# Fixing where TensorE's operands start in SBUF: 256-column slices 1024 bytes apart, at 64 modulo 256 bytes, weights at 128

## The diff under test

The base of the weights' buffers is moved to 128 modulo 256 bytes. A unit is 4096 bytes long and a block of 128 weights 512 bytes, so all of them lie at that phase; spare places in the arena are moved to the same phase. The activations of stages with 256 columns get views of their own, 256 columns (1024 bytes) from slice to slice, with the base at 64 modulo 256 bytes. Stages with 272 columns keep the pitch of 1088 bytes. Instructions, their order and their shapes stay.

```diff
+ROW = 256
+PHASE, WPHASE = 64, 128
...
         self.K, self.units = K, []
+        K.at += (WPHASE - K.at) % ROW
         self.raw, at = K.place("raw", NRAW * UNIT)
...
         h, at = self.place("hT_hi", 8 * T3)
-        self.Hf, self.H = p3(h[:, :], 8), p3(self.alias("hh", at, 8 * T3)[:, :], 8)
-        l, at = self.place("hT_lo", 8 * T3)
-        self.Lf, self.L = p3(l[:, :], 8), p3(self.alias("hl", at, 8 * T3)[:, :], 8)
-        self.HL = (self.H, self.L)
+        l, lat = self.place("hT_lo", 8 * T3)
+        self.Hf, self.Lf = p3(h[:, :], 8), p3(l[:, :], 8)
+        self.X = {T: [self.even(f"h{n}{T}", a, 8, T) for n, a in (("h", at), ("l", lat))] for T in (T1, T3)}
...
+    def even(self, name, at, k, T):
+
+        if T == T1:
+            at += (ROW + PHASE - at) % ROW
+        return p3(self.alias(name, at, k * T)[:, :], k)
+
+    def start(self, pos, phase):
+
+        return pos + (phase - self.Aat - 4 * pos) % ROW // 4
...
-            t = pe.mm3(ps[:, 0:T], K.W.col(u, k), [x[:, k, 0:T] for x in K.HL], k == 0, k == 7)
+            t = pe.mm3(ps[:, 0:T], K.W.col(u, k), [x[:, k, 0:T] for x in K.X[T]], k == 0, k == 7)
...
-        self.mT = [K.over("mT" + "hl"[i], 13312 + 2048 * i, 8, T1) for i in range(2)]
-        spare = [K.alias(f"mes{i}", K.Aat + 4 * (10240 + UNIT * i), UNIT)[:, :] for i in range(3)]
+        self.mT = [K.over("mT" + "hl"[i], K.start(13376, PHASE) + 2048 * i, 8, T1) for i in range(2)]
+        spare = [K.alias(f"mes{i}", K.Aat + 4 * (K.start(10240, WPHASE) + UNIT * i), UNIT)[:, :] for i in range(3)]
...
-        k.hf = (k.over("hfh", 0, NF, T3), k.over("hfl", NF * T3, NF, T3))
-        k.spare = [k.alias(f"spare{i}", k.Aat + 4 * (2 * NF * T3 + UNIT * i), UNIT)[:, :] for i in range(3)]
+        k.hf = {T: [k.over(f"hf{n}{T}", k.start(NF * T3 * i, PHASE) if T == T1 else NF * T3 * i, NF, T)
+                    for i, n in enumerate("hl")] for T in (T1, T3)}
+        k.spare = [k.alias(f"spare{i}", k.Aat + 4 * (k.start(2 * NF * T3, WPHASE) + UNIT * i), UNIT)[:, :] for i in range(3)]
```

More of the change, by code:

```diff
@@ L293, in __init__ @@
         h, at = self.place("hT_hi", 8 * T3)
-        self.Hf, self.H = p3(h[:, :], 8), p3(self.alias("hh", at, 8 * T3)[:, :], 8)
-        l, at = self.place("hT_lo", 8 * T3)
-        self.Lf, self.L = p3(l[:, :], 8), p3(self.alias("hl", at, 8 * T3)[:, :], 8)
-        self.HL = (self.H, self.L)
+        l, lat = self.place("hT_lo", 8 * T3)
+        self.Hf, self.Lf = p3(h[:, :], 8), p3(l[:, :], 8)
+        self.X = {T: [self.even(f"h{n}{T}", a, 8, T) for n, a in (("h", at), ("l", lat))] for T in (T1, T3)}
         self.yT = p3(self.place("yT", 8 * T3)[0][:, :], 8)
         self.sq_, at = self.place("sq", 8 * T3)
-        self.sq, self.sqR = p3(self.sq_[:, :], 8), p3(self.alias("sqr", at, 8 * T3)[:, :], 8)
+        self.sq, self.sqR = p3(self.sq_[:, :], 8), {T: self.even(f"sqr{T}", at, 8, T) for T in (T1, T3)}
         self.rstd = p3(self.place("rstd", 3 * T3)[0][:, :], 3)
@@ L716, in high @@
         act.wait_ge(*self.prev.x(k))
-        act.act(self.K.H[:, k, 0:self.T], self.K.xT[:, k, 0:self.T], ACT.Copy, scale=self.gain(k)).then_inc(self.hh.h, 1)
+        act.act(self.K.X[self.T][0][:, k, 0:self.T], self.K.xT[:, k, 0:self.T], ACT.Copy, scale=self.gain(k)).then_inc(self.hh.h, 1)
     def square(self, act, k):
@@ L740, in low @@
         K, T = self.K, self.T
-        dve.stt(K.L[:, k, 0:T], K.xT[:, k, 0:T], self.gain(k), K.H[:, k, 0:T].bitcast(F32),
+        dve.stt(K.X[T][1][:, k, 0:T], K.xT[:, k, 0:T], self.gain(k), K.X[T][0][:, k, 0:T].bitcast(F32),
                 ALU.mult, ALU.subtract).then_inc(self.hl.h, 1)
@@ L807, in act @@
             act.wait_ge(*self.prev.x(k))
-            act.act(K.H[:, k, 0:T], K.xT[:, k, 0:T], ACT.Copy).then_inc(self.hh.h, 1)
+            act.act(K.X[T][0][:, k, 0:T], K.xT[:, k, 0:T], ACT.Copy).then_inc(self.hh.h, 1)
     def dve(self, dve):
@@ L818, in dve @@
             dve.wait_ge(*self.hh(k))
-            dve.tt(K.L[:, k, 0:T], K.xT[:, k, 0:T], K.H[:, k, 0:T].bitcast(F32),
+            dve.tt(K.X[T][1][:, k, 0:T], K.xT[:, k, 0:T], K.X[T][0][:, k, 0:T].bitcast(F32),
                    ALU.subtract).then_inc(self.hl.h, 1)
@@ L851, in act @@
             act.wait_ge(*self.wh(k))
-            act.act(K.H[:, k, 0:T], K.sq[:, k, 0:T], ACT.Copy).then_inc(self.hh.h, 1)
+            act.act(K.X[T][0][:, k, 0:T], K.sq[:, k, 0:T], ACT.Copy).then_inc(self.hh.h, 1)
     def dve(self, dve):
@@ L866, in dve @@
                 dve.wait_ge(*self.hh(k - 1))
-                dve.tt(K.L[:, k - 1, 0:T], K.sq[:, k - 1, 0:T], K.H[:, k - 1, 0:T].bitcast(F32),
+                dve.tt(K.X[T][1][:, k - 1, 0:T], K.sq[:, k - 1, 0:T], K.X[T][0][:, k - 1, 0:T].bitcast(F32),
                        ALU.subtract).then_inc(self.hl.h, 1)
@@ L941, in __init__ @@
             self.gsc = K.sig("gsc", NF)
-        self.down = Down(K, T, wd, K.hf, NF, self.hfl, lambda n: self.mul(NF - 4 + n // 2), K.spare)
+        self.down = Down(K, T, wd, K.hf[T], NF, self.hfl, lambda n: self.mul(NF - 4 + n // 2), K.spare)
         self.exit = exit_(self.down)
@@ L958, in firsts @@
                 hi, lo = K.W.col(u + i, k)
-                pe.mm(bank[:, 0:T], hi, K.H[:, k, 0:T], k == 0, False)
-                pe.mm(bank[:, 0:T], lo, K.H[:, k, 0:T], False, False)
+                pe.mm(bank[:, 0:T], hi, K.X[T][0][:, k, 0:T], k == 0, False)
+                pe.mm(bank[:, 0:T], lo, K.X[T][0][:, k, 0:T], False, False)
             pe.wait_ge(*self.entry.hl(k))
             for i, bank in enumerate(banks):
-                t = pe.mm(bank[:, 0:T], K.W.col(u + i, k)[0], K.L[:, k, 0:T], False, k == 7)
+                t = pe.mm(bank[:, 0:T], K.W.col(u + i, k)[0], K.X[T][1][:, k, 0:T], False, k == 7)
                 if k == 7:
@@ L982, in pe @@
             K.W.need(pe, self.u + i)
-            t = pe.mm3(K.ps[i][:, 0:T], K.W.col(self.u + i, k), [x[:, k, 0:T] for x in K.HL], k == 0, k == 7)
+            t = pe.mm3(K.ps[i][:, 0:T], K.W.col(self.u + i, k), [x[:, k, 0:T] for x in K.X[T]], k == 0, k == 7)
             if k == 7:
@@ L1029, in act @@
             act.wait_ge(*self.mul(j))
-            act.act(K.hf[0][:, j, 0:T], tmp, ACT.Copy).then_inc(self.hfh.h, 1)
+            act.act(K.hf[T][0][:, j, 0:T], tmp, ACT.Copy).then_inc(self.hfh.h, 1)
             W.hi(act, u + max(2 * j + 7, 9))
@@ L1053, in dve @@
             dve.wait_ge(*self.hfh(j))
-            dve.tt(K.hf[1][:, j, 0:T], tmp, K.hf[0][:, j, 0:T].bitcast(F32), ALU.subtract).then_inc(self.hfl.h, 1)
+            dve.tt(K.hf[T][1][:, j, 0:T], tmp, K.hf[T][0][:, j, 0:T].bitcast(F32), ALU.subtract).then_inc(self.hfl.h, 1)
             W.lo(dve, u + max(2 * j + 6, 8))
@@ L1158, in __init__ @@
         self.vc2 = buf(2 * 64, 2, 64)
-        spare = [K.alias(f"nsas{i}", K.Aat + 4 * (K.pos[0] + UNIT * i), UNIT)[:, :] for i in range(3)]
+        spare = [K.alias(f"nsas{i}", K.Aat + 4 * (K.start(K.pos[0], WPHASE) + UNIT * i), UNIT)[:, :] for i in range(3)]
         self.S = buf(16 * T1, 8, 2, T1)
@@ L1164, in __init__ @@
         self.PC = buf(16 * P, 2, 8, P)
-        self.mix = (K.sqR, K.over("nsal", K.pos[0], 8, T1))
-        buf(2048)
+        self.mix = (K.sqR[T1], K.over("nsal", K.start(K.pos[0], PHASE), 8, T1))
+        buf(2048 + ROW // 4)
         self.pg = Param(K, 0, (0, 192, 0, P, d["nsa_g"]))
@@ L1190, in pe @@
         K, W, ps, ev = self.K, self.K.W, self.K.ps, self.ev
-        src = K.HL
+        src = K.X[T1]
         self.entry.pe(pe)
@@ L1603, in __init__ @@
         W = 12288
-        self.xm = [K.HL, [K.over(f"xm{i}", W + 2048 * i, 8, T1) for i in range(2)], K.HL]
+        self.xm = [K.X[T1], [K.over(f"xm{i}", W + 2048 * i, 8, T1) for i in range(2)], K.X[T1]]
         self.sc = v3(W + 4096)
@@ L1645, in __init__ @@
         self.tb, self.th, self.tl = [sg("kb_" + x, 4) for x in ("tb", "th", "tl")]
-        spare = [K.alias(f"rws{i}", K.Aat + 4 * (2048 + UNIT * i), UNIT)[:, :] for i in range(3)]
-        self.down = Down(K, T1, "l1_w_o", K.HL, 8, lambda q: self.tl(q // 2), spare=spare)
+        spare = [K.alias(f"rws{i}", K.Aat + 4 * (K.start(2048, WPHASE) + UNIT * i), UNIT)[:, :] for i in range(3)]
+        self.down = Down(K, T1, "l1_w_o", K.X[T1], 8, lambda q: self.tl(q // 2), spare=spare)
         self.exit = exit_(self.down)
@@ L1995, in act_hop @@
             act.wait_ge(*self.tb(hg))
-            act.act(K.H[:, 2 * hg:2 * hg + 2, 0:T1], self.Sb(i, 0)[:, :].rearrange("p (q t) -> p q t", q=2),
+            act.act(K.X[T1][0][:, 2 * hg:2 * hg + 2, 0:T1], self.Sb(i, 0)[:, :].rearrange("p (q t) -> p q t", q=2),
                     ACT.Copy).then_inc(self.th.h, 1)
@@ L2175, in dve_hop @@
             dve.wait_ge(*self.th(hg))
-            dve.tt(K.L[:, 2 * hg:2 * hg + 2, 0:T1], self.Sb(i, 0)[:, :].rearrange("p (q t) -> p q t", q=2),
-                   K.H[:, 2 * hg:2 * hg + 2, 0:T1].bitcast(F32), ALU.subtract).then_inc(self.tl.h, 1)
```

(44 more changed lines are left out.)

## The computation

```python
    x = first_block(
        x, l0_ffn1_pre_g, l0_ffn1_post_g, l0_ffn1_w_gate, l0_ffn1_w_up, l0_ffn1_w_down,
...
        h = h + 0.5 * rmsnorm_3(swiglu(rmsnorm_3(h, g[0]), w_ffn_in[layer, 0], w_ffn_out[layer, 0]), g[1])
```

## Where the time went without the edit

| | |
|---|---|
| median of 3 runs | 3398.8 us (3395.87 to 3410.93) |
| span of the profiled execution | 3401.5 us |
| TensorE busy, matmuls / weight loads | 3265.4 us (96%) / 3136.6 us (92%) |
| VectorE, ScalarE, GpSimd busy | 52%, 45%, 27% of the span |
| mean busy share of the DMA engines | 42% |
| mean granted TensorE clock | 0.975 of full speed |
| chain of waits that ended last | PE 85%, DVE 7%, ACT 4% |

### Its profile

The page is one execution under the profiler, slowest core; times in us unless marked ns, Lnnn a source line. Parts: engine busy times, 40 slices in busy tenths (PEclk is TensorE's granted clock), DMA queues, the critical chain, the costliest instruction groups (busy, mean ns, idle before and its releaser), DMA issues.

```text
span 3401.5 us, 65089 instructions
## 1 busy us (share of the span) xinstructions
PE 3265.4 (96%) x27906; PEld 3136.6 (92%) x27906; DVE 1780.3 (52%) x3018; ACT 1514.1 (45%) x2528; POOL 910.9 (27%) x486
## 2 busy tenths in 40 slices
PE   8998999999899999998989999999999999999999
PEld 8997999997788999988978899999889999986998
DVE  5456555548664545356576444454535446445543
ACT  5444444544323544447454544444424435443442
POOL 3321232332343322322211222233113223221222
PEclk9999999999899999999999999999999999998999
DMA  6552354554202555543433445455324544530353
GB/s 224 186 171 78 137 186 168 186 174 155 69 3 87 185 174 179 186 139 114 154 106 115 134 150 176 145 177 175 110 69 142 174 162 154 175 131 26 134 175 114
DMA packets 133391, 484.61 MB, mean 142 GB/s; under 512 B 14959, under 2 KB 17151, under 8 KB 132399
## 3 DMA queue, kind: packets, MB, share of 16 engines
q1 hardware_dynamic: 131120, 470.25, 41.1%
q0 software_dynamic: 1984, 10.19, 0.9%
HBM read 479.34 MB, written 1.05 MB: 141 GB/s over the span
## 4 chain that ended last, share of the span: by engine, by line
PE 85%; DVE 7%; ACT 4%; issue 2%; POOL 1%; DMA 0%; SPq 0%; DVEq 0%; ACTq 0%; POOLq 0%
PE ps L182 84%; DVE lo L159 1%; ACT arena L179 1%; ACT hi L179 1%; PE ps L190 1%; DVE tmp L167 1%; DVE arena L159 1%; ACT L179 1%; DVE arena L167 1%; DVE yT L167 1%; POOL small L159 0%; ACT hh L179 0%; DVE xT L159 0%; DVE small L176 0%; POOL arena L159 0%
## 5 line engine op out<-in xcount | busy, mean ns | idle before, releaser
L182 PE MATMUL ps<-hh,lo 128*128 128x256 f32 (+1 forms) x4624 | 1313.2, 286 | 0.0
L182 PE MATMUL ps<-hh,hi 128*128 128x256 f32 (+1 forms) x4336 | 1240.9, 289 | 31.3 <-DVE hl L167 8.8
L182 PE MATMUL ps<-hl,hi 128*128 128x256 f32 (+1 forms) x4336 | 1197.2, 286 | 1.2 <-DVE hl L159 1.2
L159 POOL TENSOR_TENSOR lo<-raw,hi 128x1024 fp32r<-128x1024 f32 x271 | 689.4, 2544 | 1800.3 <-ACT hi L179 1800.1
L179 ACT ACTIVATE hi<-raw 128x1024 fp32r<-128x1024 f32 x814 | 852.2, 1051 | 440.6 <-PE ps L182 326.4
L159 DVE TENSOR_TENSOR lo<-raw,hi 128x1024 fp32r<-128x1024 f32 x543 | 700.1, 1293 | 551.8 <-ACT hi L179 531.4
L182 PEld LDWEIGHTS ps<-hh,lo 128*128 128x128 f32 x4624 | 884.8, 191 | 0.0
L182 PEld LDWEIGHTS ps<-hh,hi 128*128 128x128 f32 x4336 | 830.6, 192 | 43.6 <-ACT arena L179 12.4
L182 PEld LDWEIGHTS ps<-hl,hi 128*128 128x128 f32 x4336 | 809.1, 191 | 1.6 <-DVE hl L159 1.4
L182 PE MATMUL ps<-hfh,lo 128*128 128x256 f32 (+1 forms) x1760 | 499.0, 284 | 0.0
L182 PE MATMUL ps<-hfh,hi 128*128 128x256 f32 (+1 forms) x1520 | 430.8, 283 | 0.0
(11 more groups left out here) (366 smaller groups left out, 3939.6 us busy)
## 6 DMA issues: line engine op xcount, KB each, us to landing
raw<-in_l_ffn_w_gate SPq DMA_DIRECT2D x88, 512.0 KB, 3.5
raw<-in_l_ffn_w_up SPq DMA_DIRECT2D x88, 512.0 KB, 3.6
raw<-in_l_ffn_w_down SPq DMA_DIRECT2D x88, 512.0 KB, 3.5
raw<-in_g SPq DMA_DIRECT2D x88, 512.0 KB, 3.5
raw<-in_u SPq DMA_DIRECT2D x88, 512.0 KB, 3.5
raw<-in_d SPq DMA_DIRECT2D x88, 512.0 KB, 3.5
raw<-in_ffn_w_gate SPq DMA_DIRECT2D x44, 512.0 KB, 3.4
raw<-in_ffn_w_up SPq DMA_DIRECT2D x44, 512.0 KB, 3.5
```

What stands on the lines that cost most here:

```text
L159: return self.e.tensor_tensor(o, a, b, op)
L182: return self.e.matmul(o, a, b, start=first, stop=final, skip_group_check=loose)
```

## Expected

TensorE was taken to bound the kernel where the change acts; 0.1 to 0.6 ns on some 11,600 matmuls meant 1 to 7 us off 3398.8, so 3392 us was predicted, between 3376 and 3403.

## Timing with the edit

New time over old: 0.9878, so faster.

The changed kernel takes 3358.6 us (median of 4 runs, 3349.2 to 3361.1), the kernel before, measured with it, 3400.4 us (4 runs). The ratio is 0.9878 with an interval of 0.9858 to 0.9897: 1.2% faster, 42 us.

A forecast was written before the change was run, and what follows sets the result against it.

The forecast's parts named there:

- Where the time would move: Feed-forward stretch from 85 to 170 us: TensorE busy all 85.00 us, so only a shorter step between two matmuls shortens the end.
- Steps of 272 columns: Stages of 272 columns: they keep their pitch and gain nothing.
- some 11,600 matmuls: Matmuls that move: 8400 launches in three rows plus 3168 in the down projections of six feed-forward blocks.
- How much a step can shrink: Step between 256-column matmuls: 0.1 to 0.6 ns less per matmul, 1 to 7 us off 3398.8.
- three matmuls taking 0.35 or 0.36 us for each slice: Feed-forward, 99.72 to 107.89 us, step 118.4 ns: a dear phase would show every fourth slice, but hardly does.
- the projection of the memory tokens: From 1873.76 to 1883.30 us, slices 1024 bytes apart at one phase: 81 launches, 117.8 ns, as sample of the change.
- The bound on a larger gain: Moved matmuls, every slice at 0.35 us: 1.7 ns less each, 20 us, 3379 us; faster by over 0.5%: 0.22.
- The strongest way to a slower kernel: New fixed phase pair is the dear one, every slice 0.36 us: 19 us more, 3418 us; slower by over 0.5%: 0.08.

## Afterwards

### Why the prediction missed

**Where the time would move: right.** The prediction said that only TensorE's step between two matmuls counts, and that a shorter one goes straight into the end. The mean step fell by 4.15 ns; times the 12,960 matmuls of 256 columns that is 54 us, and the profiled span fell from 3401.5 to 3347.2 us. Steps of 272 columns stayed at 125.7 ns, as it said they would. The prediction counted some 11,600 matmuls as moved; 12,144 left the pitch of 1088 bytes, which is a small part of the miss.

**How much a step can shrink: wrong, and this is the step that failed.** It put 0.1 to 0.6 ns per matmul, 1 to 7 us; 4.15 ns was measured. Both readings under that term were faulty. (Its 117.9 ns for the stretch from 85 to 170 us also divides by two or three launches that were already in flight; without them it is 118.3, too little to matter.)

First, it concluded from three matmuls taking 0.35 or 0.36 us for each slice that the starting phase (the start modulo 256 bytes) does not matter. Those starts were rounded to 10 ns. At the trace's 1 ns the median over 237 units of the kernel before gives, for the four phases 192, 0, 64 and 128 in turn, 117 + 117 + 118 = 352, 115 + 121 + 119 = 355, 118 + 120 + 119 = 357 and 117 + 118 + 119 = 354 ns, the next four slices within 1 ns of that: a fixed pattern with single steps from 115 to 122 ns. Even the slice that starts at 64, the phase of the change, took 357 ns there, while with every slice at 64 three matmuls take 340 ns. Three launches on one slice are too few to show its price. The same trace has places with more: an output projection of a mixer runs 24 launches on one slice before it goes to the next. These are the first launches on the slices that start at 0, 64, 128 and 192 in the built program, and the first one behind them, with the weights of the 96 launches between at 128 (start, duration, operation):

```profile
1058.03 0.28 PE L182 MATMUL ps<-hh,hi 128*128 128x256 f32 x1
...
1060.87 0.28 PE L182 MATMUL ps<-hh,hi 128*128 128x256 f32 x1
...
1063.59 0.28 PE L182 MATMUL ps<-hh,hi 128*128 128x256 f32 x1
...
1066.45 0.28 PE L182 MATMUL ps<-hh,hi 128*128 128x256 f32 x1
...
1069.28 0.28 PE L182 MATMUL ps<-hh,rws 128*128 128x256 f32 x1
```

The 24 launches take 2.84, 2.72, 2.86 and 2.83 us: 118.3, 113.3, 119.2 and 117.9 ns each. The trace has 16 such groups of some 12 or 24 launches in the normed input's buffers at 64, and all 16 come down to 113.3 ns after the first five steps (13 of 16 in the kernel with the pitch put back); the 16 at 192 stay at 117.8, the 15 at 0 at 118.8, the 16 at 128 at 119.2 ns on average. So each phase has its price against weights at 128, and the better step could be read before the change. It shows where the phase stays for 12 launches or more. A gate or up projection gives a slice only three, and in the down projections the high and the low part of a slice lay 128 bytes apart modulo 256.

Second, it took a stretch that already had a constant pitch, the projection of the memory tokens at 117.8 ns, as the sample of what the change would give. That stretch had the moving operands 64 bytes above the weights' phase. Two kernels with this distance everywhere had the step of 113.3 ns in 1 of their 12 feed-forward blocks of 256 columns, and the projection ran in the slower of two steps. It is no evidence on the other: in the changed kernel the same projection still takes 117.8 ns, and the feed-forward blocks 113.3.

**The bound on a larger gain: wrong for the same reason.** The prediction took the best slice seen, 0.35 us for three matmuls, as the floor, 20 us in all, and a larger gain as something no row bore out. With constant addresses three take 340 ns, and the groups of 12 and 24 launches in the trace of the kernel before had shown it.

**The strongest way to a slower kernel: real, but not for this pair.** The prediction feared that the new fixed pair of phases would be a dear one. A fixed pair that is worse than the rotation exists. With the moving operands at 0 and the weights at 128 the step was 118.7 or 120.0 ns and the kernel took 3410.6 us against 3393.4, one run each.

**The main cause.** TensorE's stream of 256-column matmuls, each with its own weight load, has more than one steady rate. With slices 1088 bytes apart the phase changes after three launches at most in the main loops of the feed-forward blocks, before a steady rate is reached, and their gate and up projections run at 118.3 ns on average. With slices 1024 bytes apart and the moving operands 64 bytes below or above the weights' phase it locks, after a handful of matmuls, into 113.3 or 117.8 ns and keeps it for the 1,420 matmuls or more of a feed-forward block. Two things were needed. The constant pitch: with the pitch of 1088 put back alone the kernel took 3398.9 us, ratio 1.0003 (0.9990 to 1.0017). And the right side: with the same pitch but the moving operands at 192 it took 3390.1 us, ratio 0.9982 (0.9967 to 0.9996), with one of six feed-forward blocks at 113.3 ns, and with only the weights moved, to 0, 3397.6 us and none (one run). Shifting both by 64 kept four of six and 3368.5 us (one run). So neither operand's own phase decides; what fits all of these is where the two lie against each other, and it sets odds, not a certainty: two executions of the changed kernel had six and four blocks at 113.3 ns, 3347.2 and 3361.1 us of span.

The Trainium skill, "TensorE: Matmul & The Clock Gate", section "Step-by-step: what each phase is for", says that the moving operand and the weight load have read ports of their own, so that loading the next weights takes no read bandwidth from the running matmul. By that rule the weights' place should not touch the step. Here it does, and the measurement decides: moving the weights alone by 128 bytes took the mean step from 113.9 or 115.0 ns to 117.5 ns. The same page of the Trainium skill, section "Back-to-back issue gap", gives 262 cycles for an isolated matmul of 256 columns; the best steady step here was 272.

**What stays open.** Why the stream has these rates, and what at a block's entry tips it into one of them, was not shown: that the reads of the two operands get in each other's way fits the dependence on their distance, but no record in the trace shows such a stall. No kernel was run with a distance of 0 throughout; the groups of 12 and 24 launches at it in the trace before, 119.2 ns, suggest that it would be slow. Four of the five fixed pairs rest on a single profile each, three of them on a single run.

### What to carry to other kernels

When TensorE reads 100% busy, count its launches per microsecond and compare the step with the columns streamed: busy time and clock are blind to a loss of 12 cycles in 284. Keep the slices of moving operands at a pitch that does not change their start modulo 256 bytes, and try the distance to the weights' phase on the chip, since a bad constant distance was slower than a rotating one. Read steps at the trace's finest resolution and over many launches at one address, which the kernel at hand may already hold, and do not take one stretch at a steady rate for the only rate there is.

### What was unexpected in the hardware

The same instructions at the same addresses run at two exact steady rates, 113.33 and 117.78 ns (272 and 282.7 cycles at 2.4 GHz), taken within about five launches of a block's entry, not always the same one in the next execution, and held for up to 179 us. With the operands 128 bytes apart there are two others, 118.7 and 120.0 ns. The draw can therefore make part of the spread between runs of the changed kernel: one feed-forward block of 1,420 matmuls is worth 1,420 x 4.45 ns = 6.3 us, and its four runs lie 12 us apart.
